# Last block of experts: the pair is computed fourth, a triple is computed last in halves, and the last norm's rows are spread by products

### Which function is being tuned?

```
hid = silu(x_e @ w_gate[e]) * (x_e @ w_up[e])        # 1024 -> 256, for the tokens x_e of expert e
y   = y + weight * (hid @ w_down[e])                 # 256 -> 1024, added to the token's row
out = layer_norm(ALPHA * x + y, ln2_w, ln2_b)        # over 1024 features, eps 1e-5
```

### Which lines change?

- The order of the units is: triples 0, 1, 2, then the pair as unit 3 (`PAIR`), then the other seven triples as units 4 to 10. An expert's slot is its place in this order mod 6 (`W2_SLOT`), so from unit 4 on a triple's three slots are those of two earlier units; SP waits for each expert's own predecessor.
- The last triple's tokens (unit 10, `LAST`) are gathered in unit 7 (`EARLY`), behind out(7), and not in unit 9.
- The last triple is loaded and computed in pieces: gates of its three experts, ups of the three, then the first 512 columns of the three downs, then the second. Its products follow these pieces, and add(9) is split in two around them.
- The norm's rows are no longer spread by DMA. Four DMAs of 2 KB bring them to one partition each (`row_parts`), and in units 5 and 6 (`ROW_ROUNDS`) PE multiplies a column of ones by them (two products of 1 x 512 each) and ACT copies the result to the place of `lone_down`, which is free by then.
- `combine` goes through column halves first. The norm takes statistics per half, starts its rows when both square roots are there, writes the first result of a half row back to PSUM, and gives the fourth half row to ACT (scale and shift) and POOL (times w, plus b).

```diff
+LONE, PAIR = 3 * TRIPLES, 3
+E2_ORDER = [*range(3 * PAIR), LONE, LONE + 1, *range(3 * PAIR, LONE)]
+W2_SLOT = [E2_ORDER.index(e) % W2_SLOTS for e in range(E2)]
...
         for j, n in enumerate(("ln2_w", "ln2_b")):
-            ln_rows[n] = w2[4][:, DM * j:DM * (j + 1)]
+            ln_rows[n] = lone_down[:, DM * j:DM * (j + 1)]
...
+                act.wait_ge(*count("l2_shift", 1))
+                act.activation(x_sb[:, 1, 512:1024], bank(3), ACT.Identity, scale=self.rs[:, 1:2], bias=self.shift)\
+                   .then_inc(inc("l2_normal"), 1)
+
+            def gpsimd(self, pool):
+                c = slice(512, 1024)
+                pool.wait_ge(*count("l2_normal", 1))
+                pool.tensor_tensor(x_sb[:, 1, c], x_sb[:, 1, c], ln_rows["ln2_w"][:, c], ALU.mult).then_inc(inc("l2_weighted"), 1)
+                pool.wait_ge(*count("l2_weighted", 1))
+                pool.tensor_tensor(x_sb[:, 1, c], x_sb[:, 1, c], ln_rows["ln2_b"][:, c], ALU.add).then_inc(inc("l2_last_out"), 1)
...
+                dve.wait_ge(*count("l2_sd", NT))
+                step(dve.reciprocal(self.rs, self.sd))
+                dve.scalar_tensor_tensor(self.shift, self.mean_var[1][:, 0:1], -1.0, self.rs[:, 1:2], ALU.mult, ALU.mult)\
+                   .then_inc(inc("l2_shift"), 1)
                 for t in range(NT):
-                    for n in range(2):
+                    for n in range(2 - t):
                         c = slice(512 * n, 512 * n + 512)
-                        dve.scalar_tensor_tensor(x_sb[:, t, c], bank(2 * t + n), self.mean_var[t][:, 0:1], ln_rows["ln2_w"][:, c],
+                        dve.scalar_tensor_tensor(bank(2 * t + n), bank(2 * t + n), self.mean_var[t][:, 0:1], ln_rows["ln2_w"][:, c],
...
-            SPARE = 2
-            nth = lambda u: SPARE + 2 if u == LAST else u if u <= SPARE + 1 else u + 1
+            EARLY = 7
+            ROW_ROUNDS = (5, 6)
+            nth = lambda u: EARLY + 2 if u == LAST else u if u <= EARLY + 1 else u + 1
...
+            def load_half_down(sp, s, e, n):
+                c = slice(512 * n, 512 * n + 512)
+                src = D["expert_w_down_2"][bass.ds(e, 1)].rearrange("o d n -> (o d) n")
+                sp.dma_start(downs(w2[s])[:, :, c], src.rearrange("(p k) n -> p k n", p=P)[:, :, c])\
+                  .then_inc(inc(f"m2_half_loaded{n}"), 16)
...
                     def ins(u):
...
-                        sp.wait_ge(*count("m2_in", u - 1))
                         for e in experts_of(u):
-                            load_in(sp, e % W2_SLOTS, e)
+                            sp.wait_ge(*count("m2_in", before_in_slot(e) + 1))
+                            load_in(sp, W2_SLOT[e], e)
...
+                    for u in range(3, LAST):
                         ins(u)
+                        if u == PAIR:
+                            load_row_parts(sp)
                         outs(u)
...
-                    sp.wait_ge(*count("m2_in", LAST))
-                    load_last_ln_rows(sp)
+                    sp.wait_ge(*count("m2_in", LAST - 1))
+                    for e in experts_of(LAST):
+                        load_in(sp, W2_SLOT[e], e, (0,), "m2_gates_loaded")
+                    for e in experts_of(LAST):
+                        load_in(sp, W2_SLOT[e], e, (1,))
+                    sp.wait_ge(*count("m2_down", LAST - 1))
+                    for n in range(2):
+                        for e in experts_of(LAST):
+                            load_half_down(sp, W2_SLOT[e], e, n)
...
+                            if u in ROW_ROUNDS:
+                                pe.wait_ge(*count("l2_parts_loaded", 64))
+                                spread_row(ROW_ROUNDS.index(u))
+                            combine(turned[(u - 1) % 2], False)
                         turn_of(u)
...
+                        if u == EARLY:
+                            y_taken(u)
                             gather_for(LAST)
-                            taken = nth(LAST)
...
                     groups[LAST] = weights_of(LAST)
+                    y_taken(LAST - 1)
+                    add_half(LAST - 1, 0)
+                    pe.wait_ge(*count("m2_tokens", 2 * nth(LAST)))
+                    pe.wait_ge(*count("m2_gates_loaded", 48))
+                    half_products_in(tokens_of(LAST), groups[LAST], 0)
+                    in_loaded(LAST)
+                    half_products_in(tokens_of(LAST), groups[LAST], 1).then_inc(inc("m2_in"), 1)
+                    add_half(LAST - 1, 1)
                     turn_of(LAST)
+                    pe.wait_ge(*count("m2_turned_out", LAST + 1))
+                    for n in range(2):
+                        pe.wait_ge(*count(f"m2_half_loaded{n}", 48))
+                        half_products_down(turned[LAST % 2], [downs(w) for w in groups[LAST]], n).then_inc(inc("m2_half_down"), 1)
+                    for n in range(2):
+                        pe.wait_ge(*count(f"m2_half{n}", 1))
+                        add_half(LAST, n, True)
```

More of the change, by code:

```diff
@@ L81, in shape_constants @@
     put("triple_numbers", np.broadcast_to(c % HALF_ROOM + 1 + HALF_ROOM * (c // HALF_ROOM == 0), (P, 4 * HALF_ROOM)))
[L82 removed]
+    w2_at = np.array([W2_AT[W2_SLOT[e]] for e in range(3 * TRIPLES)]).reshape(TRIPLES, 3)
     put("w2_first", np.broadcast_to(w2_at[:, 0], (P, TRIPLES)))
@@ L2828, in rows @@
                 dve.tensor_scalar(residual, ident, DEEPNORM_ALPHA, None, ALU.mult).then_inc(inc("r2_rows"), 1)
-            return Stage(tensor=tensor, vector=vector, scalar=scalar, parts=(None, rows, None))
+            return Stage(tensor=tensor, vector=vector, scalar=scalar, v=ones, parts=(None, rows, None))
         routing2 = route2()
@@ L2841, in __init__, with half_statistics, variance @@
                 self.mean_var = [tiny(2) for t in range(NT)]
-                self.ms, self.sd, self.rs, self.unread = tiny(NT), tiny(NT), tiny(NT), tiny(1)
-            def statistics(self, dve, t):
+                self.ms, self.sd, self.rs, self.unread, self.shift = tiny(NT), tiny(NT), tiny(NT), tiny(1), tiny(1)
+            def half_statistics(self, dve, t, n):
+                return dve.bn_stats(self.parts[t][:, 6 * n:6 * n + 6], bank(2 * t + n))
+            def variance(self, dve, t):
                 step = vchain(dve)
-                for n in range(2):
-                    last = dve.bn_stats(self.parts[t][:, 6 * n:6 * n + 6], bank(2 * t + n))
-                step(last)
                 step(dve.bn_aggr(self.mean_var[t], self.parts[t]))
@@ L2940, in experts_of, with before_in_slot @@
             def experts_of(u):
-                return range(3 * u, min(3 * u + 3, E2))
+                return range(LONE, E2) if u == PAIR else range(3 * triple(u), 3 * triple(u) + 3)
+            def before_in_slot(e):
+                at = E2_ORDER.index(e) - W2_SLOTS
+                return next(u for u in range(LAST + 1) if E2_ORDER[at] in experts_of(u))
             def pair_units(eng, unit):
@@ L3107, in out_of, with y_taken, add_half, spread_row @@
                         products_down(turned[u % 2], weights, tokens_taken)
-                    def add(u):
+                    def y_taken(u):
                         pe.wait_ge(*count("m2_y0", u + 1))
                         pe.wait_ge(*count("m2_y1", u + 1))
-                        combine(turned[u % 2], u == LAST)
+                    def add_half(u, n, last=False):
+                        for t in range(NT):
+                            mm = pe.matmul(bank(2 * t + n), turned[u % 2][:, (2 + t) * P:(3 + t) * P],
+                                           y_sb[:, 512 * n:512 * (n + 1)], start=False, stop=last)
+                            if last:
+                                mm.then_inc(inc("m2_combined"), 1)
+                    def spread_row(j):
+                        for h in range(2):
+                            r = slice(32 * (2 * j + h), 32 * (2 * j + h) + 1)
+                            mm = pe.matmul(y_ps[:, 512 * h:512 * h + 512], routing2.v[r], row_parts[r], start=True, stop=True)
+                        mm.then_inc(inc("l2_spread"), 1)
                     groups = {}
-                    for u in range(LAST - 1):
+                    for u in range(LAST):
                         groups[u] = weights_of(u)
@@ L3285, in vector @@
                 either(dve, few, many)
-                for t in range(NT):
-                    dve.wait_ge(*count("m2_combined", t + 1))
-                    finish.statistics(dve, t)
+                for n in range(2):
+                    for t in range(NT):
+                        dve.wait_ge(*count("m2_combined", 2 * n + t + 1))
+                        last = finish.half_statistics(dve, t, n)
+                        if n:
+                            step(last)
+                            finish.variance(dve, t)
                 finish.rows(dve)
```

203 lines of the change are left out of this document (106 added, 97 removed), and 5 rows, old and new, of the table SHARED.

### What did one profiled run look like?

One profiled execution on the slowest core, in us unless ns is written; L12 is line 12 of the kernel. 1 busy time (PEld: TensorE's weight loads), 2 busy tenths in 40 slices (PEclk: granted clock), 3 DMA queues, 4 the chain that ended last, 5 costly groups with the idle time before them and its releaser, 6 DMA issues.

```text
span 1251.6 us, 19945 instructions
## 1 busy us (share of the span) xinstructions
PE 1095.6 (88%) x8898; PEld 616.4 (49%) x8898; DVE 412.7 (33%) x821; ACT 205.2 (16%) x433; POOL 125.9 (10%) x148
## 2 busy tenths in 40 slices
PE   9999999987666766766899999999999999999886
PEld 7644546442222222322364546888878565455332
DVE  5356744011000000100126976654276351111103
ACT  3221433000000000000000012211232032222111
POOL 0010000010000895000003640000000000000000
PEclk9999999999888888888999999999999999999998
DMA  9423749999999999999993475311345769999993
GB/s 347 151 77 126 319 183 377 428 427 427 428 426 427 426 429 428 426 427 428 427 371 103 157 204 195 135 69 34 127 178 220 291 245 407 424 426 425 426 423 121
DMA packets 59623, 379.11 MB, mean 303 GB/s; under 512 B 5775, under 2 KB 9231, under 8 KB 37775
## 3 DMA queue, kind: packets, MB, share of 16 engines
q1 hardware_dynamic: 58048, 370.69, 72.9%
q10 hardware_dynamic: 1486, 7.09, 1.8%
HBM read 375.15 MB, written 1.05 MB: 301 GB/s over the span
## 4 chain that ended last, share of the span: by engine, by line
PE 64%; DMA 30%; DVE 3%; ACT 2%; issue 1%; SPq 0%; DVEq 0%
DMA arena<-in_w_expert_up 14%; PE psum L515 12%; PE psum L518 10%; DMA arena<-in_w_expert_gate 7%; DMA arena<-in_w_expert_down 4%; PE psum L3038 4%; PE psum L1498 4%; PE psum L887 3%; PE psum L2440 3%; DMA arena<-in_expert_w_in 3%; PE psum L1531 3%; DMA arena<-in_expert_w_down 2%; PE psum L3062 2%; PE psum L2687 2%; PE psum L2536 2%; PE psum L1142 2%
## 5 line engine op out<-in xcount | busy, mean ns | idle before, releaser
L1498 PE MATMUL psum<-arena 128*32 128x256 f32 x2048 | 145.7, 433 | 88.7 <-DMA arena<-in_w_expert_up 54.2
L515 PE MATMUL psum<-arena 128*128 128x512 f32 x352 | 157.4, 598 | 3.2 <-ACT arena L553 1.6
L1498 PEld LDWEIGHTS psum<-arena 128*32 128x32 f32 x2048 | 69.2, 121 | 165.0 <-DMA arena<-in_w_expert_up 68.9
L1531 PE MATMUL psum<-arena 128*32 128x512 f32 x480 | 116.6, 636 | 15.1 <-DMA arena<-in_w_expert_down 9.8
L518 PE MATMUL psum<-arena 128*128 128x256 f32 x544 | 123.2, 382 | 1.0 <-ACT arena L1979 1.0
L518 PEld LDWEIGHTS psum<-arena 128*128 128x128 f32 x544 | 101.4, 189 | 18.0 <-issue 2.6
L515 PEld LDWEIGHTS psum<-arena 128*128 128x128 f32 x352 | 64.8, 190 | 81.7 <-issue 81.4
L3038 PE MATMUL psum<-arena 128*32 (+2 forms) x608 | 72.3, 605 | 7.9 <-DMA arena<-in_expert_w_in 6.2
L1567 DVE TENSOR_TENSOR arena<-arena,psum 128x256 f32<-128x256 f32 x16 | 6.8, 423 | 206.9 <-ACT arena L1548 206.9
L1531 PEld LDWEIGHTS psum<-arena 128*32 128x32 f32 x480 | 29.0, 116 | 91.2 <-issue 65.0
L1677 POOL TENSOR_TENSOR arena<-arena 128x16 f32<-128x16 f32 (+6 forms) x64 | 43.6, 682 | 152.2 <-DMA arena<-in_ssm_bc 147.3
(11 more groups left out here) (502 smaller groups left out, 1273.1 us busy)
## 6 DMA issues: line engine op xcount, KB each, us to landing
arena<-in_w_expert_gate SPq DMA_DIRECT2D x32, 2048.0 KB, 25.2
arena<-in_w_expert_up SPq DMA_DIRECT2D x32, 2048.0 KB, 26.4
arena<-in_w_expert_down SPq DMA_DIRECT2D x31, 2048.0 KB, 24.8
arena<-in_expert_w_in SPq DMA_DIRECT2D x28, 2048.0 KB, 20.3
arena<-in_w_in SPq DMA_DIRECT2D x19, 2048.0 KB, 8.4
arena<-in_expert_w_down SPq DMA_DIRECT2D x32, 1024.0 KB, 16.4
arena<-in_w_out SPq DMA_DIRECT2D x4, 2048.0 KB, 7.7
arena<-in_expert_w_in SPq DMA_DIRECT2D x8, 1024.0 KB, 11.4
```

The source lines that it names most:

```text
L515: mm = pe.matmul(o, lhs[:, k, sub * P:(sub + 1) * P], w[:, k, :], start=(k == 0), stop=(k == kt - 1))
L1498: mm = pe.matmul(ps[32 * c:32 * c + 32], xin[:, e, k], w[:, j, 256 * n:256 * n + 256], start=(k == 0), stop=(k == KD - 1))
L1531: mm = pe.matmul(y_ps[at:at + 32, 512 * n:512 * n + 512], hid_T4[:, j, half], w[:, j, 512 * n:512 * n + 512], start=(half == 0 and j == 0) ...
```

### How long did it take before?

| | |
|---|---|
| runs shown, us | 1250.92, 1251.77, 1252.93 (median 1251.77) |
| profiled execution, its own time | 1253.72 us |
| its span in the trace | 1251.6 us (2.1 us lie around it) |
| PE busy | 1095.6 us, 88% |
| mean granted clock of PE | 0.959 |
| moved by DMA | 379.11 MB (of 10^6 bytes), mean 303 GB/s |

### What happened to the run time?

Change in run time: -0.59%.

| | before | after |
|---|---|---|
| median of five runs, us | 1252.33 (1250.92 to 1253.38) | 1245.9 (1243.02 to 1246.78) |
| profiled execution, its own time | 1253.72 | 1246.55 |
| its span | 1251.6 | 1244.6 |
| unit 0's first product to the end of the span ("the stage" below) | 224.6 | 217.0 |
| last add's end to the end of the span | 10.4 | 9.5 |

The changed kernel is faster by 0.59%: ratio 0.9941 with an interval of 0.993 to 0.9952, which is 7.4 us of 1252.33 (6.0 to 8.8). The medians alone differ by 6.4.

The account below looks back on a forecast made before the run. The prediction took the load stream to bound the second experts, then an end no load hides. Gains of 6.7 us before the norm and 1.15 in it make 7.85, giving a median of 1243.9 us; range 1241 to 1248.5.

Parts of the forecast that it names:

- the forecast's condition: Main case for the end: PE's own work sets it, with loads within a microsecond; chance 0.60.
- the loads still set the end: Rival: the stream lags beyond PE's slack at unit 9 or the last loads; 3 us lag gives 1246.5; chance 0.28.
- The stream's line: Expert loads: landings lie on a line through PE's waits, 2.52 us per MB; last ups at 1219.9.
- rows of 2 KB: Last triple's half downs: 394 GB/s against 426, so these 3 MB take 0.6 us longer.
- dry queue: Early loads, around the pair and unit 4: the stream could run empty; 0.3 us taken, bounds 0 and 2.
- PE's chain: PE from unit 2 to the last add: into(9) at 1198.6, end at 1234.2 against 1241.2, 7.0 us less.
- the row products: PE, ahead of an add: two pairs at 1.8 us each add 3.6 us, not hidden.
- The early gather: PE in unit 7: gathering unit 10's tokens, with the wait for y's copy, adds 4.5 us.
- The clock: PE's granted clock: 1.00 throughout; a load wait above 2 us would bring back the lower one, costing 1.7 us.
- The norm: From the last add's end to the end of the span: 9.25 us against 10.4, a gain of 1.15.
- Nothing is won: Rival: the tail grows by what the order saves, stream ending near 1236; time 1251.8; chance 0.06.
- slower: Rival: slots come free too late for units 4 and 5, the queue empties; 14 us gives 1256.5; chance 0.06.

Follow-up runs that it names:

- no row products: Changed kernel without the two pairs of products that spread the norm's rows and ACT's copies of them: stage 218.1 us against 217.0, ratio 0.9946.
- hidden gather: Changed kernel with unit 10's gather behind into(8) and not ahead of it, so PE waits for no copy of y: stage 218.0 us, ratio 0.9946.
- light stream: Changed kernel without the 1 MB load of expert 31's downs, expert 30's standing in: stage 216.0 us against 217.0, ratio 0.9943.
- late gather: Changed kernel with the last triple's tokens gathered in unit 9 and not in unit 7: stage 220.5 us against 217.0, ratio 0.9969.
- old norm: Changed kernel with all four half rows of the norm on DVE, first results in SBUF, each half starting at its own root: stage 218.0 us, ratio 0.9936.
- whole last loads: Changed kernel with the last triple's gates and ups as one load per expert, downs as another: stage 222.3 us against 217.0, ratio 0.9978.
- rows by DMA: Changed kernel with the norm's rows spread by two 512 KB DMAs behind unit 5's downs, without PE's products for them: stage 219.5 us, ratio 0.9964.

### Why was the prediction right, step by step?

The number came out in the stage: 217.0 us for a forecast of 224.6 - 7.85 = 216.8. The mechanism came out by half. The two chains do lie within a microsecond, as the forecast's condition says. But the one that ends last is not PE's: PE waits 0.88 us for the last ups, less work on PE wins nothing (no row products, hidden gather), and an earlier landing does (light stream). On that point the rival "the loads still set the end" was right.

The median, 1245.9, lies 2.0 above the forecast and inside the range. Of that, 0.2 is the stage and 0.6 is before's own median, now 1252.33 for 1251.77. The remaining 1.2 stays open: the median run has no trace. Ahead of the stage the code is the same, yet the profile of after starts unit 0 0.6 us later, and the runs of after scatter by 3.8. Of the five runs of after the two that took longest have mean granted clocks of 0.954 and the shortest 0.961; their spans are 1244.6, 1244.7 and 1241.0.

Times below are counted from unit 0's first product, 1026.98 before and 1027.59 after.

- **The stream's line.** The forecast for the last ups, 1219.9 + 0.3, is 193.2 behind unit 0; they came at 193.46. Unit 9's gates and ups were forecast for 170.5; the rows where a kernel waited for them say 170.7 to 171.6 with a full stream as it is (no row products, late gather, old norm, hidden gather). A line through PE's waits at 2.52 us per MB predicts landings to a microsecond, after a reordering too. Taken singly, its two small corrections are less good: 385 GB/s for rows of 2 KB (the forecast's 394 is a mean that takes in some larger rows) and a dry queue of 0.3 that shows as a dip but not in the landing.
- **PE's chain.** into(9) was forecast 171.6 behind unit 0 and started at 170.65, without a wait. The mis-sized term is the row products: 1.06 us a pair to the next row and not 1.8, from 1125.66 to 1126.72, since their passes run two at a time (last section). That is 1.5 us in all. The early gather took 1180.02 - 1171.80 = 8.22 us from out(7) to into(8), 4.8 more than the 3.5 without it; forecast 4.5. So PE reached the ups at 192.6, 0.6 before its forecast, and waited 0.88 where 0.3 was allowed. The last add ended 6.7 us earlier than before, forecast 6.7: PE's surplus went into the wait. That this term agrees so well is luck as far as PE's sum goes; the landing fixed it.
- **The clock.** It is 1.00 in 1160 to 1180 and into(9) takes 7.05: the 1.7 us are back, as forecast, and the experiments that brought back a wait of 2.47 us or more (whole last loads, no row products, late gather, rows by DMA) lost 1.4 to 1.7 us with it again. The rival's "a wait above 2 us" is not borne out: the earlier trace rows itself has a wait of 2.09 us with products of 7.07 us behind it.
- **The norm.** Forecast 9.25 us, measured 9.5. The first row is on the forecast (1.89 for 1.9), DVE's six instructions too (4.45 for 4.55). The missing 0.35 is at the end: from DVE's last row to the last store's landing 3.15 us, forecast 2.8. POOL did not slow DVE, whose instructions stay at 0.75. The Trainium skill, "GPSIMD Engine Reference", section Key points, names contention with VectorE instructions in a 2-port perf mode or with two SBUF inputs. All of those beside POOL in the norm have one input in PSUM, since the first result of a half row is written there, and the trace shows no contention. With both in SBUF beside POOL, elsewhere in this kernel, has 1.75 us; in the norm no run tried it.
- **The rivals.** "The loads still set the end" had 0.28, and in its plain form (the end hangs on a late landing) it is true: whole last loads, no row products, late gather, rows by DMA and hidden gather all follow it. Its lag is 0.9 us and not 3, so its price is 1.0 us, the difference to the light stream, and not 2.6. "Nothing is won" and "slower" did not come; no load ahead of unit 10 is waited for.

The experiments undo the parts one at a time. Whole last loads, late gather and rows by DMA cost 5.3, 3.5 and 2.5 us, together more than the 7.6 gained, so they are no shares of it. The order itself, the pair early and a triple last, was not undone, nor were the pieces tried with the pair last: what it is worth is not shown.

What else stays open is the microsecond by which the same stream lands earlier or later from one run to another, and whether an earlier release of unit 0's slots would pay. The stream moves 29 GB/s in 1028 to 1030 and nothing in the next 2 us, since SP issues no load until 1031.31. By the light stream it can give 1.0 us at most, and it wasn't tried.

### What carries over to other kernels?

When a load stream sets the end, count everything from a common start and lay a line through the waits: it gives landings after a reordering to a microsecond. Then place work of the compute engine ahead of the landing that is waited for, and cut the last loads so that products can start on what has landed; undoing either costs 3.5 to 5.3 us here, 1.7 of it the clock's, and neither moves a landing. Once the two chains are within a microsecond, shortening the one that ends first gives nothing and the other at most that microsecond; and it can cost, as without the row products, where a wait of 2.47 us brought the clock down.

### What was not expected?

- **SP is held by its own issues.** In the timeline of SP's queue the six half downs take 19.54 us:

```profile
1198.48 19.54 SPq L2955 DMA_DIRECT2D arena<-in_expert_w_down  x6
```

  A single one of them took 10.17 us, the median 1.87, while three whole downs in the kernel with whole last loads took 1.29. Behind it stand only the stores at 1238.57, so it costs nothing here.
- **The row products' passes run two at a time.** They have 512 columns as the add's do, yet four passes take 1.13 us (1125.66), and the four of half an add 1.98 (1214.60). A single pass is no shorter than the add's. In the timeline of after, narrowed to two passes at a time, and in the two lines' own views (shortest, median and longest pass in ns):

```profile
1125.66 0.70 PE L3184 MATMUL psum<-arena 1*128 1x512 f32 x2
1126.19 0.59 PE L3184 MATMUL psum<-arena 1*128 1x512 f32 x2
1214.60 1.13 PE L3175 MATMUL psum<-arena 128*128 128x512 f32 x2 [0.81 <-DVE arena L3327]
```

```profile
L3184 PE MATMUL psum<-arena x8: 587/640/692, 1125.7 to 1145.4; 1*128 1x512 f32 x8
L3175 PE MATMUL psum<-arena x16: 592/592/697, 1214.6 to 1234.5; 128*128 128x512 f32 x16
```

  Two passes of row products are through in 0.70 us, two of the add in 1.13. The two products of a pair read one row each, 32 partitions apart; that this is what lets them overlap was not tested.
- **The ups land late in the stream.** The DMA view of after for 1217 to 1218 and for 1219 to 1220, ahead of their start at 1221.05:

```profile
DMA packets 114, 0.39 MB, mean 387 GB/s; under 512 B 6, under 2 KB 6, under 8 KB 87
DMA packets 192, 0.38 MB, mean 383 GB/s; under 512 B 11, under 2 KB 11, under 8 KB 190
```

  The ups come in rows of 8 KB, the half downs in rows of 2 KB. In the first microsecond 27 of 114 packets are still of 8 KB, in the second 2 of 192: most of the queue is at the downs some 3 us before the last rows of the ups are through, and PE waits for those. Whether an even end would save the wait of 0.88 us was not tried.
- **POOL at 1.09 us** for 128 x 512 beside DVE, where the earlier trace rows has 1.27.
